# Pages of cached keys and values: sixteen partitions with eight consecutive tokens each

## The chip, the cores and the metric

The kernel runs on one core of a Trainium2 chip. The metric is the device time of one execution in microseconds. Times of instructions and transfers come from one profiled execution.

## What is computed

The program is one decoder layer with two branches, for a prompt of 1,040 positions (16 meta tokens and 1,024 prompt tokens) and for eight sample sequences of one new token each, which have 1,024 past tokens in a paged cache. What matters here is the attention branch of the samples:

```python
def sparse_attend(q, k_sel, v_sel, q_pos, idx, valid):
    s = jnp.einsum('btgrd,btkgd->btgrk', q, k_sel).astype(jnp.float32) * HEAD_DIM ** -0.5
    dist = (q_pos[None, :, None] - idx).astype(jnp.float32)
    s = s - alibi_slopes()[None, None, :, :, None] * dist[:, :, None, None, :]
    s = jnp.where(valid[:, :, None, None, :], s, -jnp.inf)
    p = jax.nn.softmax(s, axis=-1).astype(v_sel.dtype)
    return jnp.einsum('btgrk,btkgd->btgrd', p, v_sel).reshape(B, T, ATTN_W)
```

`idx` are the 256 past positions with the highest scores of an indexer. The cache is `cache_k` and `cache_v`, of shape (1, 80 pages, 128 tokens, 2 key heads, 128), and `page_table` names the eight pages of each sequence. A page of keys or values is 128 tokens of 1 KB, 128 KB in one piece in memory.

## The kernel before

The layer runs in this order: norm and turn of the tokens; the input projection in blocks of 128 output channels (line 373 does its products, two split weights at a time), with the indexer and the pool branch among the blocks; the prompt's attention (lines 1801, 1835 and 1815) in 18 units of 128 queries and four heads; the samples' attention; the output projection (line 1955) with residual and final norm. Each engine has its own list of instructions, written out by hand, and waits on semaphores; there is no planner. SP, ScalarE and POOL issue DMAs, each in the order of its list.

**Pages.** `load_pages` (line 516) loads one half of a sequence's eight pages: four DMAs, each of a page into `dst[:, page, :]`, so that every partition gets one token, 1 KB, and page number `k` of the sequence stands in column block `k` of the slot. A slot is 128 partitions by eight blocks of 256 numbers. The page's place comes from registers which line 621 loads. SP loads pages 0 to 3 of a sequence and POOL pages 4 to 7. Keys are loaded beside the prompt's attention: POOL all 32 of its key pages behind the turn of the new keys, SP four pages with each of the units 2 to 9. Values have slots that are in use till the prompt's attention has turned its last probabilities; then both queues start (`load_values`): SP the sequences 0, 1, 2, 3, 6 and 7, 24 DMAs; POOL all eight sequences, 32 DMAs. Behind its 24 SP has the store of the last attention unit (line 784), four loads of `orow` (`load_operand`, line 802: rows of the mixed activations, 524 KB each), the first block of `w_out` (line 317), and the pages of the sequences 4 and 5.

**Samples' attention on TensorE.** `turn_keys` (line 1859) transposes the eight blocks of a sequence and a key head into PSUM, ScalarE (line 1105) and VectorE (line 1481) copy them out by turns, 16 times in all. Line 1879 lays the bias of each past token (distance and choice of the indexer, from `score_of(NTILE - 1)[32:40]`, one row for each sequence) under the 64 rows of scores; `sample_scores` (line 1870) adds the products of queries and keys. A column of the scores is a past token, the last one the new token. Then maximum, exponential (line 1112), transposes of the probabilities block by block (line 1896), and the products with the values (line 1912), block `k` of the probabilities with block `k` of the values. The sum goes through line 1922 and line 1506 to the store of `osamp` (line 821).

**What ScalarE does in between.** In its list of key copies (line 1105) stand the first two `operand_hi` (line 1098), which split `orow` and wait for its load: one behind the copy of turn 10, one behind that of turn 12:

```python
            for m in range(0, NSAMP * KVH, 2):
                act.wait_ge(S["sk_turned"], m + 1)
                ...
                nc.scalar.activation(turned_keys(m), psf[:, 2048:3072], ACT.Copy).then_inc(S["sk_copied0"], 1)
                ...
                if m in (10, 12):
                    operand_hi((m - 10) // 2)
```

TensorE turns the keys of turn 14 when those of turn 12 have been copied.

Of the kernel before, what the change touches and what calls it, by code (L numbers as in the profile page):

```python
# [25 lines left out]
NTILE = -(-T // 128)  # L26
# [4 lines left out]
PAST, PAGE, NPAGES = 1024, 128, 8  # L31
# [40 lines left out]
def keys_of(i):  # L72

    return min(128 * (i + 1), L)
# [7 lines left out]
def banks(width):  # L82

    return [(c, min(BANK, width - c)) for c in range(0, width, BANK)]
# [3 lines left out]
K_ID, K_TQ, K_ESEL, K_ONEB, K_SLOPE, K_TOKEN, K_CINV, K_STATE, K_S = np.cumsum(  # L88
    [0, 128, NTILE, 128, 8, 1, TAIL, 4 * 16, 4 * 8]).tolist()
# [24 lines left out]
def build(nc, io):  # L114
# [19 lines left out]
    with ExitStack() as top:  # L134
# [3 lines left out]
        def sb(name, shape, dt=F32, ctx=top):  # L138
            return ctx.enter_context(nc.sbuf_tensor(name, shape, dt))
# [3 lines left out]
        psf = ps[:, :, :].rearrange("p b c -> p (b c)")  # L143
        cst = sb("cst", [128, K_S])
# [110 lines left out]
        def score_of(i):  # L255
            return score[:, SOFF[i]:SOFF[i] + keys_of(i)]


        S = {}
# [138 lines left out]
        def spread(i):  # L398

            return 128 if i == NTILE - 1 else rows_of(i)  # L400
# [10 lines left out]
        def indexer_order():  # L411
            steps = steps_of(B_MAIN, NX1)
            order, early = steps[:HALF], steps[HALF:]
            done, cost = 0, [keys_of(i) + 200 for i, _, _ in IUNITS]
            for u in range(len(IUNITS)):
                order.append(("head", u))
                until = len(early) * sum(cost[:u + 1]) // sum(cost)
                order += early[done:until]
                done = until
            return order  # L420
# [39 lines left out]
        def logit_column(u, w):  # L460

            return 1536 if u % 2 == 0 else 3072 - (w - 2 * BANK if w > 2 * BANK else 0)
# [49 lines left out]
        def turned_keys(m):  # L512

            return (skt0, skt1)[m // 4 % 2][:, m % 4, :]

        def load_pages(q, src, dst, b, half, arrived):

            first = half * NPAGES // 2
            for k, page in enumerate(page_ids(q, b, first, NPAGES // 2)):
                q.dma_start(dst[:, first + k, :], src[0, bass.ds(page, 1), :, :, :].rearrange("o s d e -> (o s) (d e)")  # L520
                            ).then_inc(S[arrived], 16)

        def load_keys(q, b, half):
            if b == 6:
                for n in (B_OUT - 2, B_OUT - 1):
                    q.wait_ge(S[f"stored{parity(n)}"], 16 * uses(n))
            if b == 7:
                q.wait_ge(S["ak_lo"], 1)
                q.wait_ge(S["knew_kept"], 1)
            load_pages(q, ck, key_slot(b), b, half, f"ck_in{half}")  # L530

        def load_values(q, b, half):
            if b in (4, 5):
                q.wait_ge(S["sk_turned"], 4 * 3 + b - 4 + 1)
            load_pages(q, cv, value_slot(b), b, half, f"cv_in{half}" if b < 4 else f"cv{half}_in{b}")
# [82 lines left out]
        def page_ids(q, b, first=0, count=NPAGES):  # L618

            at = b * NPAGES + first  # L620
            _, ids = nc.values_load_multi_w_load_instructions(  # L621
                pages[0:1, at:at + count], engines=[q.engine], min_val=0, max_val=NPHYS - 1)
            return ids
# [972 lines left out]
        def _(pe):  # L1596
# [47 lines left out]
            for what, *x in indexer_order():  # L1644
# [4 lines left out]
                i, k = IUNITS[u][0], IUNITS[u][2]  # L1649
                n = queries_of(u)  # L1650
                rows, w = spread(i), keys_of(i)
# [7 lines left out]
                o = logit_column(u, w)  # L1659
# [5 lines left out]
                for part in (whole, rest):  # L1665
                    if part is rest and rest:
                        pe.wait_ge(S["relu_done"], u)
                    for m in (khi, klo):
                        for c, cw in part:
                            last = nc.tensor.matmul(psf[0:rows, o + c:o + c + cw], qst[:, n % 2, k, 0:rows], m[:, c:c + cw],  # L1670
                                                    start=m is khi, stop=m is klo)
                last.then_inc(S["logits"], 1)

            for what, *x in samples_order():
# [9 lines left out]
                if what == "turn":  # L1684
                    j = x[0]
# [10 lines left out]
                if what == "logit":  # L1696
                    j = x[0]
# [5 lines left out]
                    for c, w in banks(PAST + 1):  # L1703
                        last = nc.tensor.matmul(psf[:, 1536 + c:1536 + c + w], qbd[:, j, :], ikt[:, c:c + w],
                                                start=j == 0, stop=j == NSAMP // 2 - 1)
                    last.then_inc(S["slogits"], 1)
                if what == "sum":
                    pe.wait_ge(S["srelu"], 1)
                    for c, w in banks(PAST + 1):
                        last = nc.tensor.matmul(psf[32:40, 1536 + c:1536 + c + w], cst[:, K_ONEB:K_ONEB + 8], rsc[:, c:c + w],  # L1710
                                                start=True, stop=True)
# [15 lines left out]
            rows = NSAMP * PAD  # L1727
# [36 lines left out]
            for i in range(NTILE):  # L1764
# [7 lines left out]
                for b in range(2 * KVH):  # L1772
                    at = slice(128 * i, 128 * i + n)
                    src = kin[:, b, at] if b < KVH else vin[:, b - KVH, at] if i < NTILE - 1 else vtail[:, b - KVH, :]
# [74 lines left out]
            def turn_keys(m):  # L1849

                b, g = sample_turn(m)
                if m == 0:
                    for half in range(2):
                        pe.wait_ge(S[f"ck_in{half}"], 8 * NPAGES * NSAMP)
                if m >= 2:
                    pe.wait_ge(S[f"sk_copied{m % 2}"], m // 2)
                for k in range(NPAGES):
                    o = 2048 + 1024 * (m % 2) + 128 * k
                    last = nc.tensor.transpose(psf[:, o:o + 128], key_slot(b)[:, k, 128 * g:128 * g + 128], ident)
                last.then_inc(S["sk_turned"], 1)  # L1860
# [14 lines left out]
            pe.wait_ge(S["gated"], len(AUNITS) - 1)  # L1875
            turn_keys(1)
            pe.wait_ge(S["gated"], len(AUNITS))
            for c, w in banks(PAST + 1):
                nc.tensor.matmul(psf[:, c:c + w], cst[32:40, K_ESEL:K_ESEL + 128],
                                 score_of(NTILE - 1)[32:40, c:c + w], start=True, stop=False)  # L1880
            turn_keys(2)
            turn_keys(3)
            pe.wait_ge(S["qz_made"], 1)
# [18 lines left out]
            for half in range(2):  # L1902
# [6 lines left out]
                for k in range(NPAGES):  # L1909
                    for j in range(4):  # L1910
                        b = j + 4 * half
                        nc.tensor.matmul(sample_out(b), spt[:, k, 32 * j:32 * j + 32], value_slot(b)[:, k, :],
                                         start=k == 0, stop=False)
# [28 lines left out]
            for u in range(UNITS):  # L1942
                n = B_OUT + u
                pe.wait_ge(S["evac"], before(n) + 1)
                for s in range(2):
# [3 lines left out]
                    for n0, a in enumerate(OPERAND_ORDER[s * HALF:(s + 1) * HALF]):  # L1949
                        k = a % HALF  # L1950
                        if u == 0:
                            pe.wait_ge(S["o_lo"], s * HALF + n0 + 1)
                        for w, x in ((whi, 0), (whi, 1), (wlo, 0)):
                            for c, (t0, tn) in enumerate(OUT_CHUNKS[u // NOUT]):
                                last = nc.tensor.matmul(ps[:, 3 * pair(n) + c, 0:tn], w[:, s, k, :],  # L1955
                                                        oparts[:, a, x, t0:t0 + tn],
                                                        start=a == OPERAND_ORDER[0] and w is whi and x == 0,
                                                        stop=a == OPERAND_ORDER[-1] and w is wlo)
# [120 lines left out]
```

## Time and profile before

| what | us |
|---|---|
| median of 3 runs | 1863.67 (1861.11 to 1864.1) |
| the profiled execution | 1862.65 |
| its span, first to last instruction | 1860.5 |
| TensorE busy | 1754.4 |
| VectorE busy | 967.8 |
| ScalarE busy | 570.9 |
| POOL busy | 236.5 |

The span is what the views divide up; the 2.2 us between it and the execution's time lie around it. Busy time is an average over stages: TensorE's 94% doesn't say that every stage hangs on it.

### The profile page before, as it was taken

The page shows a single profiled execution, that of the slowest core. Times are in us where ns is not written, and L with a number is a line of the kernel's source. Part 1 is how long each engine was busy: PE and PEld are TensorE (multiplying, and loading weights), DVE is VectorE, ACT ScalarE, POOL GpSimd, SP SyncE. Part 2 cuts the span into 40 slices and gives each one's busy share as a digit, 9 for nine tenths or more (in the row PEclk, how much of TensorE's full clock was granted, in tenths as well). Part 3 has the DMA queues.
Part 4 walks back from the last instruction along what each step waited for, and adds up shares of the span by engine and source line. Part 5 has one row for each costly group of instructions (what it writes and reads, how often), then busy time and mean ns, then how long its engine had stood idle before and what let it go on. Part 6 is the DMA issues. An engine that isn't in the chain of part 4 may idle for free.

```text
span 1860.5 us, 26571 instructions
## 1 busy us (share of the span) xinstructions
PE 1754.4 (94%) x10546; PEld 1625.3 (87%) x10546; DVE 967.8 (52%) x1574; ACT 570.9 (31%) x856; POOL 236.5 (13%) x236
## 2 busy tenths in 40 slices
PE   5999989998999999999999999899987899999996
PEld 4899979987999999999999999666554799999996
DVE  6511257667866665657564656564563421111465
ACT  6311245551122110111112111366673312212443
POOL 5200000013000001123151610120003000000021
PEclk8999999999999999999999999999998899999998
DMA  7142333223322223232322322433438832122485
GB/s 244 35 123 83 74 80 91 69 56 87 91 80 68 70 76 102 69 132 79 121 80 79 122 80 92 128 95 85 112 93 270 297 100 69 57 60 65 141 252 190
DMA packets 252784, 200.07 MB, mean 108 GB/s; under 512 B 25424, under 2 KB 233928, under 8 KB 249991
## 3 DMA queue, kind: packets, MB, share of 16 engines
q1 hardware_dynamic: 236785, 146.12, 27.9%
q10 hardware_dynamic: 10590, 38.79, 5.5%
q0 software_dynamic: 5312, 13.83, 2.3%
q8 instruction: 66, 1.08, 0.3%
q14 instruction: 31, 0.25, 0.0%
HBM read 156.24 MB, written 42.90 MB: 107 GB/s over the span
## 4 chain that ended last, share of the span: by engine, by line
PE 81%; DVE 6%; ACT 4%; SPq 3%; DMA 3%; issue 2%; POOL 0%; ACTq 0%; DVEq 0%; POOLq 0%
PE ps L373 49%; PE ps L1955 18%; PE ps L1815 4%; PE ps L1670 3%; PE ps L1801 3%; ACT pts L1073 1%; PE ps L1835 1%; DMA orow<-mix_scratch 1%; PE ps L1750 1%; DMA qraw<-proj_scratch 1%; PE ps L1938 1%; DVE wlo L343 1%; DVE alo L1224 1%; SPq L621 1%; DVE xt L1244 1%
## 5 line engine op out<-in xcount | busy, mean ns | idle before, releaser
L343 DVE TENSOR_TENSOR wlo<-wraw,whi 128x1024 fp32r<-128x1024 f32 x152 | 196.5, 1294 | 631.5 <-ACT whi L334 631.1
L373 PE MATMUL ps<-ahi,whi 128*128 128x344 f32 (+3 forms) x1984 | 442.5, 327 | 5.7 <-ACT stage L566 2.9
L373 PE MATMUL ps<-ahi,wlo 128*128 128x344 f32 (+3 forms) x1984 | 438.4, 324 | 0.0
L373 PE MATMUL ps<-alo,whi 128*128 128x344 f32 (+3 forms) x1984 | 437.7, 324 | 0.0
L373 PEld LDWEIGHTS ps<-ahi,whi 128*128 128x128 f32 x1984 | 339.7, 189 | 12.0 <-ACT stage L566 4.4
L373 PEld LDWEIGHTS ps<-alo,whi 128*128 128x128 f32 x1984 | 340.0, 189 | 0.0
L373 PEld LDWEIGHTS ps<-ahi,wlo 128*128 128x128 f32 x1984 | 339.0, 189 | 0.0
L1955 PE MATMUL ps<-oparts,whi 128*128 128x376 f32 (+1 forms) x1536 | 322.5, 324 | 5.3 <-DVE oparts L1474 5.3
L334 ACT ACTIVATE whi<-wraw 128x1024 fp32r<-128x1024 f32 x152 | 160.9, 1059 | 473.6 <-PE ps L373 317.5
L1955 PEld LDWEIGHTS ps<-oparts,whi 128*128 128x128 f32 x1536 | 261.1, 189 | 7.8 <-DVE oparts L1474 6.8
L1955 PE MATMUL ps<-oparts,wlo 128*128 128x376 f32 (+1 forms) x768 | 204.9, 321 | 0.0
L1332 DVE MATCH_REPLACE8 score<-m,score 128x384 f32<-128x384 f32 (+6 forms) x224 | 204.3, 924 | 0.0
L1322 DVE MAX8 m<-score 128x8 f32<-128x384 f32 (+6 forms) x224 | 192.0, 926 | 0.4 <-DVE score L1332 0.2
L1955 PEld LDWEIGHTS ps<-oparts,wlo 128*128 128x128 f32 x768 | 141.5, 190 | 0.0
L1815 PE MATMUL ps<-pts,kvtok 128*128 128x512 f32 (+1 forms) x180 | 86.1, 560 | 15.0 <-ACT pts L1073 14.7
L561 ACT ACTIVATE stage<-ps 128x1032 f32<-128x1032 f32 x24 | 24.8, 1034 | 214.3 <-PE ps L373 214.2
L1447 DVE CUSTOM_DVE_ANT_0 prob<-score,ps 16x1040 f32<-16x1040 f32 (+6 forms) x56 | 52.4, 935 | 71.3 <-PE ps L1801 71.0
L2053 POOL TENSOR_TENSOR late<-late 128x512 f32<-128x512 f32 (+1 forms) x9 | 14.3, 1618 | 376.9 <-ACT ps L1156 376.9
L1073 ACT ACTIVATE pts<-ps 128x512 f32<-128x512 f32 (+2 forms) x90 | 44.5, 519 | 57.2 <-PE ps L1835 56.5
L1835 PEld LDWEIGHTS ps<-cst,prob 128*128 128x128 f32 (+1 forms) x360 | 39.4, 141 | 24.8 <-issue 24.1
L1085 ACT ACTIVATE prob<-prob,ast 16x1040 f32<-16x1040 f32 (+8 forms) x72 | 58.4, 812 | 4.2 <-DVE ast L1450 4.2
L1670 PE MATMUL ps<-khi,qst 128*128 128x512 f32 (+4 forms) x166 | 49.8, 364 | 9.8 <-ACT wraw L941 7.9
(211 smaller groups left out, 1593.9 us busy)
## 6 DMA issues: line engine op xcount, KB each, us to landing
wraw<-w_in SPq DMA_DIRECT2D x88, 512.0 KB, 3.8
wraw<-w_out SPq DMA_DIRECT2D x64, 512.0 KB, 4.5
proj_scratch<-stage ACTq DMA_DIRECT2D x36, 524.0 KB, 2.7
orow<-mix_scratch SPq DMA_DIRECT2D x16, 524.0 KB, 6.6
xt<-x_prompt SPq DMA_DIRECT2D x7, 1024.0 KB, 5.8
qraw<-proj_scratch SPq DMA_DIRECT2D x24, 256.0 KB, 4.5
fh<-x_prompt SPq DMA_DIRECT2D x5, 1024.0 KB, 9.0
y_prompt<-fh ACTq DMA_DIRECT2D x5, 1024.0 KB, 4.5
```

The source lines that it names most:

```text
L334: nc.scalar.activation(hi[:, s, :, 0:width], wraw[:, 2 * p + s, :, 0:width], ACT.Copy).then_inc(S["w_hi"], 1)
L343: nc.vector.tensor_tensor(lo[:, s, :, 0:width], wraw[:, 2 * p + s, :, 0:width], hi[:, s, :, 0:width].bitcast(F32), ALU.subtract).then_inc( ...
L373: last = nc.tensor.matmul(ps[0:width, 3 * pair(n) + c, 0:tn], w[:, s, k, 0:width], m[:, a, t0:t0 + tn], start=(a == 0 and w is hi and m is ...
L1073: nc.scalar.activation(pts[0:kn, t % 2, 0:w], ps[0:kn, 5 + t % 2, 0:w], ACT.Copy).then_inc(S["pt_copied"], 1)
L1085: nc.scalar.activation(x, x, ACT.Exp, bias=ast[0:n, 0, u % NPROB, r:r + 1], scale=slope(h), accum_out=ast[0:n, 1, u % NPROB, r:r + 1]).the ...
L1322: x = nc.vector.max(m8[0:r, m, :], score_of(t)[0:r, :])
L1332: x = nc.vector.match_replace(score_of(t)[0:r, :], m8[0:r, m, :], score_of(t)[0:r, :], NEG_TAKEN)
L1670: last = nc.tensor.matmul(psf[0:rows, o + c:o + c + cw], qst[:, n % 2, k, 0:rows], m[:, c:c + cw], start=m is khi, stop=m is klo)
L1801: last = nc.tensor.matmul(psf[0:n, o + c:o + c + cw], q[:, qbuf(u), 4 * g + r, 0:n], m[:, g, c:c + cw], start=m is akh and q is qh, stop=q ...
L1815: nc.tensor.matmul(ps[:, out_bank(v), 0:4 * n], kvtok[0:kn, j, 256 + 128 * g:256 + 128 * g + 128], pts[0:kn, t % 2, 0:4 * n], start=j == 0 ...
L1835: last = nc.tensor.transpose(ps[0:kn, 5 + t % 2, n * h:n * h + n], prob[0:n, v % NPROB, h, 128 * j:128 * j + kn], ident[0:n, 0:n])
L1955: last = nc.tensor.matmul(ps[:, 3 * pair(n) + c, 0:tn], w[:, s, k, :], oparts[:, a, x, t0:t0 + tn], start=a == OPERAND_ORDER[0] and w is w ...
```

## The change

A page goes to 16 partitions instead of 128: page `k` of a sequence to the partitions 16k to 16k + 15, each with eight consecutive tokens, 8 KB that lie in one piece in memory and in the partition. The slots have the same size as before. Block `j` of a slot now holds the tokens 8p + j, with p the partition, so that scores and probabilities stand in that order of tokens: column 128j + p is token 8p + j. Keys, probabilities and values agree in it without a further change; the bias of line 1879 is read in that order, every eighth number along the row. The number of DMAs, their queues and their waits are as before.

```diff
+        PROWS = PAGE // NPAGES
+
         def load_pages(q, src, dst, b, half, arrived):
 
             first = half * NPAGES // 2
             for k, page in enumerate(page_ids(q, b, first, NPAGES // 2)):
-                q.dma_start(dst[:, first + k, :], src[0, bass.ds(page, 1), :, :, :].rearrange("o s d e -> (o s) (d e)")
-                            ).then_inc(S[arrived], 16)
+                rows = slice(PROWS * (first + k), PROWS * (first + k) + PROWS)
+                q.dma_start(dst[rows, :, :], src[0, bass.ds(page, 1), :, :, :].rearrange(
+                    "o (p j) d e -> (o p) j (d e)", p=PROWS)).then_inc(S[arrived], 16)
...
             pe.wait_ge(S["gated"], len(AUNITS))
+            told = score_of(NTILE - 1)[32:40, 0:PAST].rearrange("p (q k) -> p k q", k=NPAGES)
             for c, w in banks(PAST + 1):
-                nc.tensor.matmul(psf[:, c:c + w], cst[32:40, K_ESEL:K_ESEL + 128],
-                                 score_of(NTILE - 1)[32:40, c:c + w], start=True, stop=False)
+                moving = told[:, c // 128:(c + w) // 128, :] if c < PAST else score_of(NTILE - 1)[32:40, PAST:PAST + 1]
+                nc.tensor.matmul(psf[:, c:c + w], cst[32:40, K_ESEL:K_ESEL + 128], moving,
+                                 start=True, stop=False)
```

## Rows read from the trace of the kernel before

**Rows 1.** The page: busy tenths of the span in 40 slices, TensorE and DMA.

```profile
PE   5999989998999999999999999899987899999996
...
DMA  7142333223322223232322322433438832122485
```

**Rows 2.** Busy time by stretch: span, engines, granted TensorE clock, DMA share, GB/s.

```profile
1420.00:1440.00 20.00, 8.89 (x61) 5.42 (x54) 5.36 (x7) 6.18 (x8) 7.97 (x16) 0.73 1.02 333
...
1500.00:1520.00 20.00, 20.00 (x121) 19.97 (x120) 4.14 (x4) 2.81 (x3) 0.00 (x0) 1.00 0.21 60
```

**Rows 3.** Chain of waits, 1392 to 1480 us: start, us, what.

```profile
1406.76 1.46 SPq L520
...
1420.09 5.38 DMA orow<-mix_scratch
...
1448.27 3.59 PE ps L1912 x64
...
1454.21 2.14 DMA mix_scratch<-osamp
```

**Rows 4.** Timeline, 1394 to 1432 us: start, us, instructions, [idle before <- releaser].

```profile
1398.93 20.64 SPq L520 DMA_DIRECT2D vslot<-cache_v  x24
...
1400.13 2.09 PE L1879 MATMUL ps<-score,cst 8*128 8x512 f32 x6
...
1410.56 2.17 PE L1859 MATMUL ps<-cst,slot 128*128 128x128 f32 x16 [0.24 <-ACT skt L1105]
...
1425.57 1.08 ACT L1098 ACTIVATE oparts<-orow 128x1048 fp32r<-128x1048 f32 x1 [8.87 <-DMA orow<-mix_scratch]
...
1427.61 1.97 PE L1859 MATMUL ps<-cst,stage 128*128 128x128 f32 x8 [6.80 <-ACT skt L1105]
```

**Rows 5.** DMA view of 1398.9 to 1421 and of 1420 to 1449 us.

```profile
DMA packets 4059, 5.04 MB, mean 228 GB/s; under 512 B 603, under 2 KB 3578, under 8 KB 4056
...
DMA packets 7993, 9.89 MB, mean 341 GB/s; under 512 B 637, under 2 KB 6495, under 8 KB 7990
```

**Rows 6.** Instructions of line 520: ns least/median/most, first and last start.

```profile
L520 SPq DMA_DIRECT2D vslot<-cache_v x24: 332/333/1457, 1398.9 to 1419.2; - x24
```

**Rows 7.** Instructions of line 815: the meta rows' load at the end.

```profile
L815 SPq DMA_DIRECT2D fh<-meta_tokens x1: 342/342/342, 1477.9 to 1477.9; - x1
```

**Rows 8.** Timeline of POOL, 1396 to 1445 us.

```profile
1408.07 0.54 POOL L520 DMA_DIRECT2D vslot<-cache_v  x1 [3.91 <-issue]
1409.97 2.29 POOL L520 DMA_DIRECT2D vslot<-cache_v  x4 [1.37 <-issue]
...
1440.35 0.54 POOL L520 DMA_DIRECT2D slot<-cache_v  x1 [0.25 <-issue]
```

**Rows 9.** DMA view, 2.92:3.2, 3.26:4.10, 1480.2:1480.9 us: packets, MB, share of 16 engines.

```profile
q1 hardware_dynamic: 19, 0.12, 106.3%
...
q1 hardware_dynamic: 31, 0.13, 112.1%
...
q1 hardware_dynamic: 30, 0.25, 88.2%
```

**Rows 10.** DMA view, 224:225.5 us (64 partitions) and 52:54 us (128 partitions).

```profile
DMA packets 501, 0.30 MB, mean 197 GB/s; under 512 B 23, under 2 KB 487, under 8 KB 501
...
DMA packets 1154, 0.58 MB, mean 291 GB/s; under 512 B 16, under 2 KB 1154, under 8 KB 1154
```

**Rows 11.** Timelines of SP and of ScalarE in 1190 to 1250 us.

```profile
1203.87 0.48 SPq L747 DMA_DIRECT2D qin<-proj_scratch  x1
...
1232.06 1.05 ACT L1055 ACTIVATE qh<-qin 128x1024 fp32r<-128x1024 f32 x1
```

**Rows 12.** Instructions on the tile orow: its 16 loads, issue to landing.

```profile
DMA to landing us min/median/max: 3.4/6.6/10.4
```

**Rows 13.** The page: DMA issues, KB each, median us to landing.

```profile
vslot<-cache_v POOLq DMA_DIRECT2D x24, 128.0 KB, 3.6
vslot<-cache_v SPq DMA_DIRECT2D x24, 128.0 KB, 3.0
```

## The prediction

> **What bounds the kernel now.** I read the page's slices first: TensorE is at 8 or 9 tenths in most of the span, and the two slices in which the DMA engines stand at 8 tenths for the only time are the 31st and 32nd [rows 1]. That is the stretch after the prompt's attention, 1398 to 1455 us, in which the sample sequences are done; after it TensorE is busy for 20.00 of 20 us [rows 2] and stays so nearly to the end. So whatever moves the samples' last store moves the end of the program by as much, and a stall elsewhere under TensorE's work costs nothing.
>
> Then the chain of waits of that stretch [rows 3]. It runs through SP: the issues of the value pages (line 520, one of 1.46 us among them), the store of line 784, and then the first of the operand loads `orow`, which lands 5.38 us after its issue at 1420.09, so at 1425.47. The timeline shows who waits for it [rows 4]: SP spends 20.64 us on 24 page issues from 1398.93; ScalarE sits 8.87 us until `orow` is there; TensorE, which needs the key copies behind that on ScalarE, sits 6.80 us, until 1427.61. So the stretch hangs on when `orow` lands, and that on SP's issues and on what stands ahead of it in the DMA engines. The DMA view says how full those are [rows 5]: 228 GB/s from 1398.9 to 1421 and 341 GB/s from 1420 to 1449, all slices of the second nearly full. The key pages come earlier, beside attention, where they have time.
>
> **The change part by part.** There are 128 page loads, 64 of keys and 64 of values, half on SP and half on POOL, before and after. Bytes, waits, order, transposes, copies and value products stay; what moves is to which partitions a page goes, and in which order of tokens the scores stand.
>
> *Issue.* SP takes 333 ns for a value page in 128 pieces [rows 6] and 342 ns for the load of the meta rows, whose form is that of the new pages: 16 rows of 8 KB to 16 partitions [rows 7]. So SP's issues cost the same: nothing, except the one stall (1.46 us instead of 0.33), which fewer pieces in the queue may take away: 0 to 1.1 us gained. POOL takes 0.54 us an issue, and its timeline shows stops of some 3.9 us after about every seven pages beside the 1.37 us ahead of each group of four; a group takes 3.7 us, yet the 32 pages run until 1440.9 [rows 8]. If the stops are for room for 128 pieces a page, they go with 16, and POOL is through by 1398.6 + 8 x 3.7 = 1428. Nothing waited for those stops; but POOL's pages then come earlier and push harder while `orow` waits. By 1420 it will have issued about 24 pages, where before it had issued 16.
>
> *Packets.* A packet of 8 KB takes 0.329 us of one engine where loads to many partitions run (88.2% of 16 engines for 0.70 us over 30 packets [rows 9]). A page is then one packet on each of 16 engines, 0.33 us: that is the lower bound of a page's cost; at the 341 GB/s of rows 5 a page takes 0.38 us.
>
> *Partitions.* This speaks the other way. Two loads of the same 512-byte packets stand in the trace: the query load to 64 partitions runs at 197 GB/s, the weight load to 128 at 291 GB/s, the engines full in both [rows 10]. And behind the meta rows, 16 partitions, the next packet of every engine is slow. The 15 packets of 8 KB (0.12 MB) in the first window take 1.063 x 16 x 0.28 / 15 = 0.32 us each; the 16 (0.13 MB) that follow take 1.121 x 16 x 0.84 / 16 = 0.94 us [rows 9], 0.61 us over the usual 0.33. So a load to 16 partitions holds all engines for about 0.32 + 0.61 = 0.93 us: the upper bound, if page after page behaves like that.
>
> The Trainium skill (SBUF — State Buffer, Door 1: The DMA port swizzle) says that a transfer's bandwidth depends on how many of 16 ports its partitions reach: 64 partitions reach 8, sixteen consecutive ones 4. The query load agrees with it (197 GB/s), and the slow packets behind the meta rows do. By its 109 GB/s for 16 partitions a page costs, as an estimate from that page, 1.2 us.
>
> Which value do I take? Four pages in a row of one queue fill 64 partitions, and POOL's half of a sequence fills the other 64 (pages 0 to 3 go by SP, 4 to 7 by POOL), so with both queues at work engines that have got out of step write to different places. At the rate of the 64-partition row a page costs 131 KB / 197 GB/s = 0.67 us, at that of the 128-partition row 0.45 us. I take 0.55 us, between those two, and keep 0.33 and 0.93 for the range.
>
> *Where that lands.* Ahead of `orow` stand 24 pages of SP and, if they go through one for one, 24 of POOL: 48 x 0.55 = 26.4 us from 1400, so 1426.4. The two 256 KB stores of the last attention units take 1.5 us at 341 GB/s, `orow` itself 1.6, POOL's eight other pages go beside it, 4.4: it lands at about 1433.9 in place of 1425.47. All that follows hangs on it in a row, up to the samples' store at 1454.21 [rows 3]: +8.4 us. The value pages themselves are not late: 64 x 0.55 = 35 us, and 6.5 MB of other traffic (14.9 MB in the two windows, less 8.4 MB of pages) 19 us, end at 1454; the second half of the value products would start at 1448.27 [rows 3] + 8.4 = 1456.7.
>
> *The scores in the new order.* Three products of line 1879, six matmuls, 2.09 us [rows 4], read their moving operand 32 bytes apart. No row shows such a read. Below: nothing. Above: four times as long, +6.3 us. Either lies under the 6.80 us in which TensorE waits for `orow`; without that cover it would count in full. I take 0.
>
> *Keys.* POOL's 32 pages run from 1197 to about 1241 and only SP's loads cross them. The one with a date is the query load issued at 1203.87, used at 1232.06 without a wait [rows 11]. At 0.55 us POOL's pages need 18 of the 29 us in which they are issued, so it has room: 0. At 0.93 they fill those 29 us and it could be some us late.
>
> Sum: 1862.65 us (this execution's own time, span 1860.5) + 8.4 = 1871.0. The median of the runs is 1.0 above the profiled one, so **1872 us**.
>
> **The rivals.**
> *The pages stay slow.* Every engine writes to the same few partitions at the same moment, and the next page finds them still in step. What speaks for it: the pieces of a page are issued to all engines at once, and the packets behind the meta rows were slow on all of them. Against: SP issues a page every half microsecond or more and POOL's come in between, so the engines' queues need not stay alike. At 0.93 us: 48 x 0.93 = 44.6, + 1.5 + 1.6 + 7.4: `orow` at 1455.1, +29.7, so about 1893; it decides from 0.7 us a page. By the Trainium skill's rule above (1.2 us) the sum would be +45, 1908 us; no run here has a row of 16-partition loads one behind the other.
>
> *Faster: larger packets, no crowding.* One mechanism: pages at 0.33 us need 48 x 0.33 = 16 us, less than SP's 20 us of issues, so nothing stands ahead of `orow`. It is issued at 1419.0 and lands after 3.4 us, the least of its 16 loads [rows 12]: 1422.4, -3.1. TensorE's clock stood at 0.73 from 1420 to 1440 [rows 2] after its pause, and eight transposes took 1.97 us there against 2.17 for sixteen before [rows 4]; with a short pause the key work may stay at full clock, up to -3.0 more. Together 1857 to 1861. It decides below 0.38 us a page. Against it stand the two rates of rows 10. It would also uncover the strided read.
>
> *No change.* At 0.40 to 0.45 us a page the queue is just emptied when `orow` comes: 48 x 0.45 = 21.6, + 1.5 + 1.6 + 3.6: 1428.3, +2.8 at the dear end: 1862 to 1867.
>
> *The change doesn't do what it says:* the pieces stay 1 KB, eight to a partition. Then the packet counts stay and the partitions still crowd; the time is the forecast's, and I give it no case of its own (2 in 10 that it is so).
>
> **Numbers.** About 0.2% (3.7 us) can be told from no change. Forecast (0.48 to 0.7 us a page, 1868 to 1881): 0.45. Pages slow (above that): 0.18. No change: 0.25. Faster: 0.12. So faster 0.12, same 0.25, slower 0.63. The range 1860 to 1892 leaves out the faster half of the fast case and most of the slow end beyond 0.9 us, some 2 in 10; the forecast's own is 1868 to 1881.
>
> **What would show it.** Packets: q1 falls by 64 x 112 = 7,168 to 229,600 and q0 by half of its pages' 4 KB packets, about 1,000. Value pages' landing, 3.0 and 3.6 us now [rows 13], rises above 5. `orow` lands after 1430, TensorE's wait of 6.80 us grows to about 15 at the same place, ScalarE's 8.87 to 17, and all after it is shifted alike. POOL's stops vanish. Line 1879 may take longer without moving anything. It is wrong if pages land in under 3 us with `orow` by 1425 (the crowding does not last), if the wait appears at the value products of line 1912 instead, or if attention from 1232 on is late.

## The result, and the profile after

| | us, median (least to most) | against before |
|---|---|---|
| before | 1863.67 (1861.11 to 1864.91, 5 runs) | |
| after | 1891.46 (1888.14 to 1893.72, 5 runs) | 1.015, 95% [1.0139, 1.0161] |

The change costs 27.8 us; 8.4 were forecast. The profiled execution of after took 1891.46 us, its span is 1889.2 (1860.5 before). Lines of the changed kernel stand three to five numbers further down: the pages' line 520 is now 523, the loads of `orow` are on 805, the transposes of 1859 on 1862, the products of 1879 and 1912 on 1884 and 1917.

The page of after, busy tenths in 40 slices, then two of its DMA queues (packets, MB, share of 16 engines), as in [rows 1]:

```profile
PE   5899989998999999999999999899983799999996
...
DMA  7142233223222223232323231834559741212486
...
q1 hardware_dynamic: 229617, 146.12, 29.3%
...
q0 software_dynamic: 4288, 13.83, 3.5%
```

The only slice of TensorE that has fallen far is the 31st, from 7 tenths to 3, where the DMA slice has risen from 8 to 9. So the loss sits in the stretch that the prediction looked at. The key pages fill theirs as well (the 26th DMA slice, from 4 to 8), and TensorE's slices there have not moved.

The chain of waits of after, 1396 to 1490 us, answers to [rows 3]:

```profile
1420.71 0.42 SPq L787
1421.18 33.35 DMA orow<-mix_scratch
...
1456.68 3.69 PE ps L1862 x16
...
1477.46 3.59 PE ps L1917 x64
...
1483.39 2.13 DMA mix_scratch<-osamp
```

The load of `orow` is issued 1.1 us later than before and lands 33.35 us after its issue instead of 5.38. The samples' store starts at 1483.39 instead of 1454.21: +29.2 us, of which 2.2 stood there already at SP's first page (1401.10 below, 1398.93 in [rows 4]), before any value page was loaded. Nor are the new key pages the reason for these 2.2: two runs below that have them, with `orow` ahead, issue POOL's first value page at 1397.87 and 1398.05, the kernel before at 1398.58 and this one at 1400.77. The other 27 are the change's. The timeline of the same stretch, as in [rows 4] and [rows 8]:

```profile
1400.77 2.22 POOL L523 DMA_DIRECT2D vslot<-cache_v  x4 [165.49 <-issue]
1401.10 19.57 SPq L523 DMA_DIRECT2D vslot<-cache_v  x24
...
1402.30 4.03 PE L1884 MATMUL ps<-score,cst 8*128 8x512 f32 x6
...
1434.12 0.48 POOL L523 DMA_DIRECT2D slot<-cache_v  x1 [3.84 <-issue]
...
1454.63 1.08 ACT L1101 ACTIVATE oparts<-orow 128x1048 fp32r<-128x1048 f32 x1 [32.82 <-DMA orow<-mix_scratch]
...
1456.68 1.97 PE L1862 MATMUL ps<-cst,stage 128*128 128x128 f32 x8 [30.75 <-ACT skt L1108]
```

ScalarE sits 32.82 us where it sat 8.87, TensorE 30.75 where it sat 6.80, at the same two places. SP's 24 issues take 19.57 us and POOL has issued its last page by 1434.6: nobody waits to issue. The transfers themselves are slow. The instructions of line 523, then of the tile `orow`, issue to landing:

```profile
DMA to landing us min/median/max: 3.1/7.5/26.9
...
DMA to landing us min/median/max: 3.2/6.5/33.6
```

Busy time by stretch (columns as in [rows 2]), and the DMA view of 1402 to 1451.5 and of 1425 to 1440 us:

```profile
1400.00:1420.00 20.00, 19.76 (x139) 13.19 (x138) 6.81 (x6) 5.12 (x5) 10.48 (x22) 0.91 1.00 140
1420.00:1440.00 20.00, 5.68 (x55) 3.78 (x53) 2.45 (x2) 1.02 (x1) 5.01 (x11) 0.78 1.04 158
...
DMA packets 2112, 7.50 MB, mean 152 GB/s; under 512 B 892, under 2 KB 1218, under 8 KB 1218
...
DMA packets 582, 2.39 MB, mean 160 GB/s; under 512 B 290, under 2 KB 290, under 8 KB 290
```

The DMA engines are full (a share of 1.04 of their time) while they move 158 GB/s; before, as full, they moved 333 [rows 2]. In 49.5 us they carry 2112 - 1218 = 894 packets of 8 KB, 56 pages: 0.88 us a page. All 56 go ahead of `orow` (its packets are of 4 KB, and the first view has none between 2 and 8 KB): SP's 24 stand before it in its queue, and POOL's 32 take their turns beside these and beside the store that follows them.

Three windows of 0.9 us at the beginning of that (the DMA view, 1403.0:1403.9, 1403.95:1404.9, 1404.95:1405.9; q0 is POOL's queue, q1 SP's; the packets that weigh 0.01 MB or less are not page data) show how the engines take them:

```profile
q0 software_dynamic: 16, 0.12, 105.0%
...
q1 hardware_dynamic: 16, 0.13, 106.4%
...
q0 software_dynamic: 16, 0.13, 106.4%
```

Sixteen packets of one queue, then sixteen of the other: within 0.9 us all engines start on one page of POOL, for its 16 partitions, then all of them on one page of SP. Engines that take the same page together like this are called in step below. A packet takes 1.064 x 0.95 = 1.0 us, more than the 0.93 that the prediction read behind the meta rows [rows 9].

### The profile page after: what moved, and what is told of

Its sections match the earlier page's. It is cut to its first block, busy times and chain, and to the rows that moved or that the text cites. A ratio compares the mean times of both kernels' runs of the same rounds, so it can differ in the third digit from the quotient of the medians.

```text
span 1889.2 us, 26571 instructions
## 1 busy us (share of the span) xinstructions
PE 1758.4 (93%) x10546; PEld 1627.2 (86%) x10546; DVE 967.7 (51%) x1574; ACT 570.7 (30%) x856; POOL 233.2 (12%) x236
## 3 DMA queue, kind: packets, MB, share of 16 engines
q1 hardware_dynamic: 229617, 146.12, 29.3%
## 4 chain that ended last, share of the span: by engine, by line
PE 80%; DVE 5%; DMA 4%; ACT 4%; SPq 3%; issue 2%; POOL 0%; ACTq 0%; DVEq 0%; POOLq 0%
PE ps L373 48%; PE ps L1960 18%; PE ps L1818 4%; PE ps L1673 3%; DMA orow<-mix_scratch 3%; PE ps L1804 2%; ACT pts L1076 1%; PE ps L1838 1%; PE ps L1753 1%; DMA qraw<-proj_scratch 1%; PE ps L1943 1%; DVE wlo L343 1%; DVE alo L1227 1%; SPq L624 1%; DVE xt L1247 1%
## 5 line engine op out<-in xcount | busy, mean ns | idle before, releaser
L1307 DVE SCALAR_TENSOR_TENSOR score<-relub,wsc,score 128x384 f32<-128x384 f32 (+5 forms) x48 | 45.7, 951 | 24.1 <-ACT relub L944 22.0
```

## The experiments

The theory after the result: a page is slow because all engines write to the same few partitions in step, and the whole loss is `orow` standing behind 56 such pages. Rivals: the 8 KB packets are slow as such; the keys or the strided read cost something; two crowded queues hinder each other, and a page alone would be cheap; SP's order alone is to blame.

**Keys alone, and the read alone.**

```diff
 # e3: keys as in the change, values and their loads as before
+                if src is cv:
+                    q.dma_start(dst[:, first + k, :], src[0, bass.ds(page, 1), :, :, :].rearrange("o s d e -> (o s) (d e)")
+                                ).then_inc(S[arrived], 16)
+                    continue
# e4: pages as before, line 1884 reads in the new order
+            told = score_of(NTILE - 1)[32:40, 0:PAST].rearrange("p (q k) -> p k q", k=NPAGES)
```

> Keys in the new form, values in the old one (their tokens no longer match, the output is not the reference's). Both theories: the keys have time beside attention, so the time is 1861 to 1868, the stretch from 1200 to 1240 has full DMA engines, and the values' stretch is as before the change. If the key pages also cost time, 1868 to 1885.

> Pages as before the change, only the bias products read their operand every eighth number (the bias then stands at other tokens than the keys, so the output is not the reference's). The six matmuls take 4.0 us instead of 2.1 and lie under the wait for the operand load, which falls from 6.8 to 4.9 us: 1861 to 1867. If they are not hidden: 1865 to 1869.

Keys alone: 1862.61 us, ratio 0.9995 [0.9982, 1.0007]. The read alone: 1863.95, 1.001 [0.9999, 1.0021]. Neither can be told from before; the first has the new read too. In the timeline of the read alone the products take twice the 2.09 us of [rows 4], and TensorE's wait behind them is 3.57 us instead of 6.80: what is added is taken out of the wait.

```profile
1398.91 4.13 PE L1883 MATMUL ps<-score,cst 8*128 8x512 f32 x6
...
1427.02 1.09 PE L1861 MATMUL ps<-cst,stage 128*128 128x128 f32 x8 [3.57 <-ACT skt L1107]
```

So the 27.8 us are the value pages'.

**Small pieces to the same 16 partitions, large pieces to partitions far apart.**

```diff
# e2: 16 neighbouring partitions, 1 KB pieces
-                    "o (p j) d e -> (o p) j (d e)", p=PROWS)
+                    "o (j p) d e -> (o p) j (d e)", p=PROWS)
# e1: 8 KB pieces, every eighth partition
-                rows = slice(PROWS * (first + k), PROWS * (first + k) + PROWS)
+                rows = slice(first + k, 128, NPAGES)
# e5: 4 KB pieces, every fourth partition, 32 of them
+                rows = slice((first + k) % 4, 128, 4)
+                cols = slice(4 * ((first + k) // 4), 4 * ((first + k) // 4) + 4)
...
```

In each of the three the bias is read in the order that fits; that part of the edits is not shown.

> The other way round: 16 neighbouring partitions as in the change, but eight pieces of 1 KB to each (partition 16k + i has the tokens i, 16 + i, ... of page k). Crowding: as slow as the change, 1883 to 1897, with packets of 1 KB at about 0.1 us each instead of 0.046. Packets: as before the change, 1860 to 1868, packets at 0.046 to 0.055.

> Two theories of the 28 us. Crowding: a page goes to 16 neighbouring partitions, and all engines push against these. Packets: the 8 KB packet itself is what is slow, or holds the other queue's small packets back, wherever it goes. Here the pieces stay 8 KB, 16 partitions a page, but every eighth partition instead of neighbours (partition 8i + k has the tokens 8i to 8i + 7 of page k). Crowding: a page costs 0.35 to 0.5 us, the first operand load lands by 1429, and the time is 1858 to 1868. Packets: as with the change, packets of 0.8 us, the operand load after 1450, 1885 to 1895.

> A page goes to 32 partitions, every fourth one (partition 4i+r), in 4 KB pieces: fewer, larger packets than in the kernel before, but no crowding. If the partitions that a page reaches set its price, a page costs between the 0.37 us of eight 1 KB packets at 0.046 us and the 0.50 us of the version with every eighth partition, orow's loads are issued at 1420 to 1424, TensorE waits 6 to 10 us at the turns, and the time is 1863 to 1868 us. If large packets themselves are slow (the rival), it stays near that version, 1871 us, or above.

| pieces of a page | us | ratio to before | GB/s with pages in flight |
|---|---|---|---|
| 16 x 8 KB, neighbours (the change) | 1891.46 | 1.015 | 131 (1404:1415), 160 (1425:1440) |
| 128 x 1 KB, 16 neighbours | 1889.24 (one run) | | 163 (1404:1412) |
| 16 x 8 KB, every eighth | 1871.38 | 1.0045 [1.0029, 1.0061] | 249 (1404:1424) |
| 32 x 4 KB, every fourth | 1866.14 | 1.0017 [1.0007, 1.0027] | 263 (1402:1421) |

The DMA views behind the last column, in the order of the table's second to fourth row:

```profile
DMA packets 969, 1.31 MB, mean 163 GB/s; under 512 B 156, under 2 KB 816, under 8 KB 968
```

```profile
DMA packets 1200, 4.98 MB, mean 249 GB/s; under 512 B 593, under 2 KB 593, under 8 KB 593
```

```profile
DMA packets 1825, 5.00 MB, mean 263 GB/s; under 512 B 609, under 2 KB 609, under 8 KB 1822
...
q0 software_dynamic: 944, 2.57, 42.6%
q1 hardware_dynamic: 878, 2.40, 40.3%
```

The rate goes with where the pieces go, not with their size. Packets of 8 KB on every eighth partition run at 249 GB/s; pieces of 1 KB on neighbours (in POOL's queue they travel as packets of 4 KB) run at 163, where the change runs at 131 to 160. On every fourth partition the engines are no longer full (42.6 + 40.3%), so the pages there wait for their issues. The Trainium skill (SBUF — State Buffer, Door 1: The DMA port swizzle) gives a formula from partition to port; by it sixteen neighbours reach 4 of 16 ports, every eighth partition 8 and every fourth all 16. The order of the rates agrees with it; the 109 GB/s that it gives for 4 ports does not (below).

Every eighth partition was to be done by 1868 and missed that. A page costs 131 KB / 249 GB/s = 0.53 us, a little over the 0.5 forecast, and a term came in that neither theory had: SP's issue takes 0.496 us where it takes 0.316 with neighbours (0.472 on every fourth), so that `orow` is issued only at 1426.02 and lands at 1433.79. Its packets, other than those of the change, lie mixed from both queues (0.10 MB of POOL's and 0.03 of SP's in 1405:1405.5). So this run doesn't separate the partitions from being in step: neighbours far out of step come down to 0.57 us a page below.

```profile
L523 SPq DMA_DIRECT2D vslot<-cache_v x24: 495/496/823, 1401.6 to 1424.8; - x24
```

The one with 1 KB pieces shows a second place for the same loss. POOL's stops (8.73 and 10.71 us in its timeline) hold its pages back, so `orow` gets through earlier, and it is the second half of the value products that waits:

```profile
1414.45 0.53 POOL L523 DMA_DIRECT2D vslot<-cache_v  x1 [8.73 <-issue]
...
1437.33 1.97 PE L1862 MATMUL ps<-cst,stage 128*128 128x128 f32 x8 [15.11 <-ACT skt L1108]
...
1474.46 0.64 PE L1917 MATMUL ps<-slot,spt 128*32 128x256 f32 x2 [11.66 <-DMA slot<-cache_v]
```

**What one page costs alone, and with a wider one beside it.**

```diff
# e10: POOL's value pages wait for the first operand
             pool.wait_ge(S["p_turned"], blocks_to(len(AUNITS)))
+            pool.wait_ge(S["o_in0"], 16)
# e8: POOL's half of the value pages on partitions 64 to 127, 2 KB pieces; keys as in the kernel before
...
+                if half == 1:
+                    q.dma_start(dst[64:128, 2 * k:2 * k + 2, :], src[0, bass.ds(page, 1), :, :, :].rearrange(
+                        "o (p j) d e -> (o p) j (d e)", p=64)).then_inc(S[arrived], 16)
+                    continue
```

> The changed kernel, with POOL's first value page held back until the first operand of orow has landed: SP's 24 pages have the engines to themselves. Theory A, a page is bound by its own 16 partitions: alone it costs 1.0 us or more, SP's pages take 24 us or more and orow lands after 1427. Theory B, two crowded queues hinder each other, and a page alone costs 0.55 us or less: SP's pages end by 1415 and orow lands by 1420. In both POOL's 32 pages come late, after orow, and the value products wait for them: 1880 to 1895 us by A, 1872 to 1885 us by B.

> Of the value pages, SP's half as in the changed kernel (16 partitions among the lower 64, 8 KB pieces); POOL's half on the upper 64 partitions, 2 KB pieces each; keys as in the kernel before. The values no longer stand in the order of the scores' tokens; the work is the same. Theory A, a page is bound by its own 16 partitions: SP's packets stay at 0.8 to 1.0 us, orow is issued so that it lands near 1440, and the time is 1870 to 1880. Theory B, two queues that both write to 16 partitions hinder each other: SP's packets fall to 0.55 us or less, and the time is 1862 to 1868.

With POOL held, the time is 1887.75 us (one run, before 1862.01 on the same chip). The DMA view of 1404 to 1420 us and the chain of waits:

```profile
DMA packets 518, 2.14 MB, mean 134 GB/s; under 512 B 258, under 2 KB 258, under 8 KB 258
...
q1 hardware_dynamic: 516, 2.11, 95.7%
```

```profile
1421.34 6.50 DMA orow<-mix_scratch
```

A page alone takes 0.957 x 16 x 16 / 258 = 0.95 us: theory A, if a little under the 1.0 that I wrote. A second queue is not what makes it slow. `orow` lands at 1427.84, only 2.4 us later than before, since only 24 pages stand ahead of it; the loss comes back as waits for POOL's late pages: the value products wait 12.31 and 10.86 us for them in the timeline, and in the chain of waits stands one more load of `orow` behind them (15.53 us from 1461.22), which is split ahead of the samples' sums.

With POOL's half on 64 partitions the time is 1874.32 us, 1.0071 [1.0044, 1.0099]: inside A's band, but SP's packets lie between A and B. In 1404 to 1412 us the DMA view shows 97 packets of 8 KB on SP's queue with 46.7% of 16 engines:

```profile
DMA packets 488, 1.59 MB, mean 199 GB/s; under 512 B 196, under 2 KB 196, under 8 KB 391
...
q1 hardware_dynamic: 195, 0.79, 46.7%
```

So 0.467 x 16 x 8 / 97 = 0.62 us each. The sum of both queues, 199 GB/s, is near the 64-partition rate of [rows 10] (197): 131 KB / 199 GB/s = 0.66 us a page. Neither theory had said that, and that the time fell into A's band is luck: ScalarE has `orow` at 1432.44, not near 1440, and the chain of waits goes through the load of `w_out` behind the pages instead (issued 1419.88, 29.24 us).

**`orow` ahead of the pages.**

```diff
# e6 (all four loads), e9 (the first of the four)
                     sp.wait_ge(S["p_turned"], blocks_to(len(AUNITS)))
+                    for n in range(4):          # e9: load_operand(0) alone
+                        load_operand(n)
                     for b in (0, 1, 2, 3, 6, 7):
                         load_values(sp, b, 0)
...
-            for n in range(4):                  # e9: range(1, 4)
-                load_operand(n)
```

> The changed kernel with SP's four loads of orow put ahead of its 24 value pages. My theory: the late orow is the whole of the loss up to the turns, so the wait of 30.75 us at the turns vanishes; the pages, still 0.85 us each and now some 6 us later, end near 1458, and the value products wait for them instead: they start near 1460 rather than 1471, and the time falls by about 10 us, to 1877 to 1884. Rival: the slow pages also hold orow's packets when it is issued first, because the 16 engines are busy with POOL's pages; then orow lands only after 1430 and the time stays above 1886.

> The changed kernel with the first of the four loads of orow ahead of SP's 24 value pages and the other three behind them. The pages are the same, and after 1405 only pages are in flight. Theory: what sets a page's price is whether the 16 engines write to the same partitions in step; 128 pieces ahead of the pages put the engines out of step, so the pages run near 205 GB/s (0.62 us each) as in the run with all of orow ahead, instead of 157; the other three loads land near 1440, and the time is 1873 to 1880. Rival: the order of the queue alone made that run faster, and a page still costs 0.82 us or more: the three loads land after 1450 and the time is 1886 to 1892.

All four ahead: 1875.65 us, 1.0072 [1.0055, 1.009], a little better than forecast. The wait at the turns is gone. But, other than I had expected, it is not pages that the value products wait for: they start at 1451.69, and the chain leads through the weights of the output product, whose load is issued at 1420.43 behind the pages.

```profile
1420.43 29.49 DMA wraw<-w_out
1449.95 1.06 ACT whi L334
```

ScalarE takes the weights in its order ahead of what the value products need; after that the chain goes through one more load of `orow` (7.95 us from 1455.46), which is split ahead of the samples' sums. And the same pages have become cheaper. The DMA view of 1414 to 1437 us, and of one short window, 1425:1425.62:

```profile
DMA packets 1145, 4.72 MB, mean 205 GB/s; under 512 B 571, under 2 KB 571, under 8 KB 571
...
q1 hardware_dynamic: 16, 0.08, 66.0%
q0 software_dynamic: 11, 0.04, 33.6%
```

205 GB/s is 0.64 us a page. In the short window the engines have pages of both queues in hand at once, where the changed kernel took them one after the other.

One of the four ahead: 1879.5 us, 1.0104 [1.0088, 1.012]. The other three loads land from 1445.62 on (the chain: issued 1420.07, 25.55 us), between the 1440 forecast and the rival's 1450, and 8.9 us earlier than `orow` in the changed kernel, though the stretch began only 1.8 us earlier (SP's first page at 1399.26). Within the run the rate of the pages rises; the DMA view of 1404 to 1412 and of 1430 to 1436 us:

```profile
DMA packets 281, 1.13 MB, mean 141 GB/s; under 512 B 143, under 2 KB 143, under 8 KB 143
...
DMA packets 332, 1.38 MB, mean 229 GB/s; under 512 B 164, under 2 KB 164, under 8 KB 164
```

From 0.93 us a page to 0.57, with nothing else in flight in either window. The rival, order alone, would have kept 0.82. I had forecast 0.62 from the start; it took 20 us to get there.

The price falls in steps. While both queues carry pages it stays, and each step down, here and in the changed kernel, stands where a packet of another queue comes between the pages: of one of the two that the view calls instruction, 8 or 16 KB. In the changed kernel a page costs 1.00 us from 1404 to 1415, 0.95 from 1415.9 to 1420.9 and 0.83 from 1422.7 to 1443. The DMA views of the first and the last of these windows, and between them two lines of 1420.9:1421.1 (the packet of the first step came at 1415.1):

```profile
DMA packets 352, 1.44 MB, mean 131 GB/s; under 512 B 176, under 2 KB 176, under 8 KB 176
...
q8 instruction: 1, 0.02, 51.2%
q14 instruction: 1, 0.01, 26.3%
...
DMA packets 795, 3.22 MB, mean 159 GB/s; under 512 B 402, under 2 KB 402, under 8 KB 402
```

With one load of `orow` ahead the packets come between 1413.4 and 1417.5 and again between 1428.5 and 1429.4: 0.93 us a page before the first, 0.70 between them, 0.57 after the second. The view of 1418.5:1428.5:

```profile
DMA packets 455, 1.86 MB, mean 186 GB/s; under 512 B 228, under 2 KB 228, under 8 KB 228
```

**Can it be made faster than both?**

```diff
# e7: the kernel before, with orow's four loads ahead as above
# e11: pages on every fourth partition (e5) and orow's four loads ahead
```

> The kernel before with SP's four loads of orow ahead of its value pages. If orow's place in SP's queue is what TensorE's 6.80 us wait at the turns hangs on, that wait goes and the time falls by 4 to 7 us, to 1857 to 1860. Rival: the pages, some 6 us later, hold the value products by as much, and the time stays within 2 us of 1863.7.

> Pages on every fourth partition in 4 KB pieces, and orow's four loads ahead of SP's value pages. With orow first, the kernel before lost what it gained because POOL's late value pages held the value products until 1448; with 32 pieces a page POOL does not stop, so its pages should have landed by 1435. Then the 7 to 8 us wait at the turns goes and nothing takes its place: 1856 to 1861 us. Rival: the value products still end on their pages, and the time is 1862 us or more.

The kernel before with `orow` ahead: 1864.49 us, 1.0008 [0.9996, 1.002], the rival. TensorE's 6.80 us wait at the turns is gone, and the second half of the value products waits for a page that POOL issues at 1442.68, late by its stops (chain of waits):

```profile
1442.68 5.34 DMA slot<-cache_v
1448.37 6.44 PE ps L1912 x64
```

On every fourth partition with `orow` ahead: **1857.9 us, 0.9979 [0.9969, 0.999]** against before, 3.9 to 4.1 us faster. Each edit alone gains nothing (1.0017 and 1.0008). Together POOL's last page goes out by 1427 (its timeline), no product waits for a page, and the chain runs through the output weights:

```profile
1424.73 2.26 POOL L524 DMA_DIRECT2D slot<-cache_v  x4 [1.35 <-issue]
```

```profile
1424.77 8.71 DMA wraw<-w_out
1433.51 1.06 ACT whi L334
1435.25 6.44 PE ps L1918 x64
...
1448.19 2.14 DMA mix_scratch<-osamp
```

## Why the prediction was wrong in size

- **The place and the mechanism were right.** Pages crowd on few partitions, `orow` lands late, ScalarE's and TensorE's waits grow where they stood (to 32.82 and 30.75 us, where 17 and 15 were forecast), and everything up to the samples' store moves along. The counts are as told: q1 229,617 (229,600 forecast), q0 about a thousand fewer.
- **The failed step is the value taken for a page: 0.55 us, because "engines that have got out of step write to different places".** Measured: 0.88 over the stretch. With 56 pages the difference is 56 x (0.88 - 0.55) = 18.5 us; 8.4 + 18.5 = 26.9 is what the chain lost in the stretch. The engines begin in step (1.00 us) and come only partly out of it while `orow` waits (0.83 from 1422.7); a single queue keeps them near it (0.95). When they are further out of step the price is 0.57 to 0.70. So both disputed values occur, nearly, and the rival "the pages stay slow" is what came, at 0.88 where it had 0.93. That the stated range, 1860 to 1892, still holds the measured time it owes to this rival, not to the sum. Its argument, that the pieces of a page go to all engines at once, was the better one; against it I set that issues half a microsecond apart let queues grow unlike, but a page that holds all engines for 0.9 us leaves none of them ahead, as I read it now.
- **The 64-partition row would have been the better value.** Two queues in order have two pages in hand, 32 partitions, not 64 or 128. Even well out of step the pages ran at 186 to 229 GB/s; the 0.45 us of the 128-partition row was out of reach, and the middle between 0.67 and 0.45 was too low from the start.
- **POOL's share.** I put 24 of its pages ahead of `orow` and eight beside it. All 32 went ahead, turn for turn; at my price for a page that would have changed nothing in the sum, since the eight were counted too.
- **Issue.** SP's issues cost 0.316 us (median) for 0.333, its longest 0.78 for 1.46, and POOL's stops went, but for one: right in the main. POOL was to be through by 1428; its last page went out at 1434.12, after a stop of 3.84 us, and nothing hung on it.
- **The strided read and the keys: 0, both right, each by its own run.** The read costs 2 us and is hidden in the wait; in the changed kernel under 30.75 us. The key pages made the DMA share of 1200 to 1240 us rise from 0.54 to 0.93, with TensorE busy 36.56 and 36.71 us.
- **The Trainium skill's rule** of the SBUF page named above, with its 109 GB/s for 16 partitions, gave 1.2 us a page and 1908 us. The sign and the place agree with the trace; the measured 0.95 us for a page alone (134 GB/s) and 0.88 with two queues stand against the figure, for pages that follow each other on other neighbours.
- **A misreading without consequence.** The 31st and 32nd are not the only DMA slices at 8 tenths: the 39th, at the program's end, is the third [rows 1]. Nothing in the sum uses it.

What stays open: that being in step sets the price is read from the windows (one queue's sixteen packets at a time, or a mixture) and from the price stepping down at packets of another queue, under the same pages. It wasn't set by itself, so how much of the rates on every eighth and every fourth partition comes from the partitions as such, and how much from engines that are not in step there, isn't separated. Nor is it shown why the pages behind one load of `orow` begin at 0.93 us and fall further at such packets than those of the changed kernel, which begin at 1.00.

## What to carry to other kernels

Count the partitions that all transfers in hand reach together, queue by queue, before trusting a larger packet: here the two queues had one page each in hand, and sixteen engines that started together stayed together until a packet of another queue came between. If fewer pieces are wanted, spread them: every fourth partition in 4 KB pieces ran at 263 GB/s with the engines not full (228 in the first window of [rows 5]) and still freed POOL's queue. Look at the issues too: on SP one took 0.472 us there, against 0.333. And when a load on the critical path stands behind a crowd, move it ahead of the crowd, then look for what is late next: here it was POOL's pages until they too were cheap.

## What the runs showed of the hardware

- Loads to 16 neighbouring partitions: 0.95 us for 128 KB alone (134 GB/s), 1.00 to 0.83 with two queues taking turns, 0.57 to 0.70 with the engines further out of step; the engines were full each time. The same bytes as 16 pieces on every eighth partition ran at 249 GB/s, with packets of both queues mixed.
- The price of the same load fell within one run from 0.93 to 0.70 and 0.57 us, in steps that stood at packets of the instruction queues, and stayed in between.
- A matmul's moving operand read 32 bytes apart (fp32) took 4.03 to 4.13 us for six of 8x512, against 2.09 in a row.
- An issue on POOL took 0.53 to 0.54 us with 128 pieces, 0.524 with 64, 0.529 with 32 and 0.484 with 16. On SP it was not the pieces: 0.316 with 16 as with 128 pieces to sixteen neighbours, 0.496 on every eighth partition, 0.472 on every fourth, 0.333 before.
- POOL's stops after some seven pages of 128 pieces were gone with 16 or 32; with 64 pieces one of 8.90 us came after twelve pages, and in the changed kernel one of 3.84 us ahead of the last.
